# Block order, dot products, row gathers and one-hots moved in a two-layer hybrid trunk with expert retrieval

## The chip, the core and the metric

The program runs on one core of a Trainium2 chip. The metric is the device time of one execution in microseconds (us), smaller is better. The core has TensorE (matrix multiplication, PE in the rows), VectorE (DVE), ScalarE (ACT), GpSimd (POOL) and SyncE (SP), each with its own instruction stream in program order; ACT, POOL and SP also issue transfers to the 16 DMA engines.

## The reference, cut to what matters

Two layers run over 544 tokens (512 of a prompt, 32 of a running stream). Each layer has a mixer, then expert retrieval over 16384 single-neuron experts, then a small gated input. The change is in the retrieval alone:

```python
q = (xb @ wq).reshape(PEER_BLOCK, PEER_HEADS, 2, PEER_HALF)
s = jnp.einsum('thsc,hskc->thsk', q, keys)
top_s, top_i = lax.top_k(s, PEER_TOPK)
cand = top_s[:, :, 0, :, None] + top_s[:, :, 1, None, :]
best_s, best_c = lax.top_k(cand.reshape(..., 256), PEER_TOPK)
e = (i1 * N_KEYS + i2).reshape(PEER_BLOCK, 128)
gate = jax.nn.softmax(best_s, axis=-1)
hid = jnp.einsum('td,tkd->tk', xb, jnp.take(u, e, axis=0))
wgt = gate * jax.nn.gelu(hid)
return jnp.einsum('tk,tkd->td', wgt, jnp.take(v, e, axis=0))
```

So every token takes 128 experts (8 heads by 16): a dot product with a row of u each, gelu, the gate, and a weighted sum of rows of v.

## The kernel before

For 448 prompt tokens (64 to 511) the kernel computes all experts densely. The 16384 experts are 128 tiles of 128; for each tile TensorE multiplies it with the tokens (`hidden`, L792, 24 matmuls of 128x448 from a high and a low part of both factors), ScalarE takes the gelu and stores it to `expert_inputs` in memory. Afterwards the second stretch (`experts`, L862) loads the stored tile, multiplies it by a dense matrix of gates (`gate_matrix`, zero almost everywhere), and multiplies that with a tile of v, again 24 matmuls. Each tile needs a copy to a high part on ScalarE (`high`, L1088, line L1091) and a subtraction on VectorE (`low`, L1477, line L1480); a ring of four buffers holds them, and the copy for three tiles ahead stands behind `gelu` (L1093) on ScalarE.

The other 96 tokens (the first 64 of the prompt and the 32 of the stream) are done by gathering: 96 rounds, in each of which POOL gathers 128 rows of u (`fetch_u`, L534, 512 KB) into a ring of three buffers (`rows_u`), VectorE takes 128 dot products in one instruction (`dot`, L1584), and later POOL gathers rows of v (`fetch_v`) which VectorE adds with weights (`gather_add`, L1679).

The gates of the dense tokens come from the routing (`route`, L1511): VectorE sorts the scores of a block of tokens. There are five blocks, with the lanes of `LANES`: 128 tokens, 64 tokens, the 96 gathered ones, 128, 128. Hidden tiles run beside the routing; the calls `between` place a `low` at some points of the sort (`Pace`, L1566). The first two blocks' gates go to memory by 128 indirect additions on POOL each (`put`, L545), in groups of 16. The last two blocks' gates are made on chip: per token, a one-hot column of its first index and one of its second times the gate, and TensorE multiplies the two (`gates`, L831; four tokens a group, two groups a hidden tile). VectorE makes these columns in `hots` (L1626): eight TENSOR_SCALAR of 128x128 a group. ScalarE copies the result to `stage`, and in `save` (L1144) stores it in eight pieces of 1 MB each for a block.

The order is that of the program text on each engine, held together by semaphores. After 76 hidden tiles beside the routing come a first one-hot stretch of 16 tiles (`hot(0)`), 8 tiles beside the saves, a second one-hot stretch of 16 (`hot(1)`), and 12 last tiles beside the second saves. SP loads no tile of v until both puts, the saves and the stores have landed (L480 to L490). Of the 96 dots, 8 stand in the saves, 16 in the second one-hot stretch, 20 in the last tiles, and 52 between the first 26 expert tiles (`V_DOTS`); the additions follow from expert tile 31 on (`V_TILE`), one a tile. POOL's order is: first put, the moves of the gathered tokens' indices (L563, L566), second put, and from its fifth group on four gathers behind each group.

## Time and profile before

| | us |
|---|---|
| runs, median (lowest to highest) of 3 | 4819.28 (4813.86 to 4835.63) |
| the profiled execution, its own time | 4815.39 |
| its span, first to last instruction | 4813.4 |
| TensorE busy | 4036.0 (84%) |
| VectorE busy | 2763.9 (57%) |
| ScalarE busy | 1372.2 (29%) |
| GpSimd busy | 1494.6 (31%) |
| chain that ended last: expert matmuls, L872 | 21% of the span |
| chain: landing of gathered rows of u | 5% |
| chain: POOL's puts, L554 | 3% |

Shares over the whole span mix stages: read a stage by itself, and ask in it which wait ends last. The granted clock of TensorE was 0.908 on the mean, and 1.00 in the stretch of expert tiles that runs without a gap.

### The profile page before, as it was taken

How to read it: one execution, taken by the hardware profiler on the slowest of the kernel's cores; microseconds unless marked ns; L12 is line 12 of the kernel's file. 1: busy time of each engine (PE TensorE's matmuls, PEld its weight loads, DVE VectorE, ACT ScalarE, POOL GpSimd, SP SyncE). 2: the span in 40 equal slices, each digit the busy share in tenths (PEclk: the TensorE clock that was granted, in tenths of full speed). 3: DMA queues.
4: the chain of work that ended last, by engine and by line, in shares of the span. 5: the costliest groups of instructions: out<-in, count | busy, mean ns of one | idle time of the engine just before them, and what ended most of it. 6: DMA issues, size and time to landing. Idle time of an engine off the chain costs nothing.

```text
span 4813.4 us, 73468 instructions
## 1 busy us (share of the span) xinstructions
PE 4036.0 (84%) x25452; PEld 3649.7 (76%) x25452; DVE 2763.9 (57%) x5678; ACT 1372.2 (29%) x1956; POOL 1494.6 (31%) x994
## 2 busy tenths in 40 slices
PE   7757588988979689999886676888899697899997
PEld 7646488787968679999684565887789586799986
DVE  3364315787647577776234543167776475777752
ACT  3322023333423123333133220233334222233321
POOL 3100020677762342221031000207776713322210
PEclk9777699999989899999897777999999898999998
DMA  3400023555476999997224000235554778999961
GB/s 105 141 1 0 16 70 115 120 129 128 114 210 200 322 323 300 311 311 269 63 78 128 1 0 25 75 119 126 126 126 121 209 232 316 313 306 313 310 231 55
DMA packets 515455, 777.19 MB, mean 161 GB/s; under 512 B 87312, under 2 KB 399280, under 8 KB 514544
## 3 DMA queue, kind: packets, MB, share of 16 engines
q1 hardware_dynamic: 298544, 480.91, 31.7%
q0 software_dynamic: 113280, 202.36, 14.9%
q10 hardware_dynamic: 103488, 92.31, 5.6%
q8 instruction: 54, 0.88, 0.1%
q14 instruction: 89, 0.73, 0.0%
HBM read 654.77 MB, written 120.47 MB: 161 GB/s over the span
## 4 chain that ended last, share of the span: by engine, by line
PE 58%; DVE 19%; DMA 7%; issue 6%; POOL 3%; ACT 3%; DVEq 2%; ACTq 2%; SPq 0%; POOLq 0%
PE ps L872 21%; PE ps L631 10%; PE ps L799 9%; PE ps L604 6%; DMA m<-in_u,m 5%; POOL gate_matrix L554 3%; PE ps L639 2%; DVE m L1480 2%; DVE m L1507 2%; DVE m L1500 2%; DVE m L1495 2%; PE ps L837 1%; ACTq L1101 1%; PE ps L808 1%; PE ps L597 1%
## 5 line engine op out<-in xcount | busy, mean ns | idle before, releaser
L799 PE MATMUL ps<-m,m 128*128 128x448 f32 x6144 | 1316.1, 374 | 127.0 <-DVE m L1480 127.0
L799 PEld LDWEIGHTS ps<-m,m 128*128 128x128 f32 x6144 | 1176.4, 193 | 240.7 <-issue 136.6
L872 PE MATMUL ps<-m,m 128*128 128x448 f32 x6144 | 1269.7, 369 | 89.3 <-DVE m L1677 88.8
L872 PEld LDWEIGHTS ps<-m,m 128*128 128x128 f32 x6144 | 1162.2, 190 | 196.8 <-DVE m L1677 102.7
L554 POOL DMA_INDIRECT gate_matrix<-m,m x512 | 835.5, 1632 | 477.1 <-DVE m L1563 246.5
L1480 DVE TENSOR_TENSOR m<-m,m 128x1024 fp32r<-128x1024 f32 x512 | 623.5, 1220 | 515.9 <-ACT m L1091 488.0
L1091 ACT ACTIVATE m<-m 128x1024 fp32r<-128x1024 f32 x512 | 539.4, 1054 | 452.9 <-DMA m<-in_v 435.9
L631 PE MATMUL ps<-m,m 128*128 128x272 f32 x3648 | 461.3, 289 | 27.4 <-ACT m L938 27.4
L631 PEld LDWEIGHTS ps<-m,m 128*128 128x128 f32 x3648 | 460.6, 190 | 28.2 <-issue 28.2
L543 POOL DMA_INDIRECT m<-in_v,m x192 | 225.5, 1174 | 730.2 <-DVE m L1685 686.4
L516 POOL TENSOR_TENSOR m<-m,m 128x1024 fp32r<-128x1024 f32 x76 | 194.2, 2557 | 704.4 <-ACT m L943 704.4
L538 POOL DMA_INDIRECT m<-in_u,m x192 | 228.7, 1191 | 518.7 <-DVE m L1588 495.8
L1098 ACT ACTIVATE m<-ps 128x448 f32<-128x448 f32 x256 | 139.5, 545 | 832.3 <-PE ps L799 683.0
L1588 DVE SCALAR_TENSOR_TENSOR m<-m,m 128x1024 f32<-128x1024 f32 x192 | 234.0, 1223 | 234.0 <-DMA m<-in_u,m 232.5
L604 PE MATMUL ps<-m,m 128*128 128x272 f32 x1152 | 273.0, 401 | 77.5 <-DVEq L1457 56.1
L604 PEld LDWEIGHTS ps<-m,m 128*128 128x128 f32 x1152 | 223.9, 195 | 126.6 <-DVEq L1457 57.0
L1167 ACT ACTIVATE m<-m 128x448 fp32r<-128x448 f32 x256 | 148.3, 579 | 488.9 <-DVE m L1672 481.4
L1672 DVE TENSOR_TENSOR m<-m,m 128x448 f32<-128x448 f32 x256 | 159.8, 624 | 217.7 <-DMA m<-expert_inputs 216.5
L1685 DVE SCALAR_TENSOR_TENSOR m<-m,m,m 128x1024 f32<-128x1024 f32 x192 | 246.6, 1285 | 44.9 <-issue 44.9
L639 PE MATMUL ps<-m,m 128*128 128x290 f32 (+1 forms) x288 | 114.0, 571 | 145.4 <-DVE m L1342 63.3
L526 POOL DMA_DIRECT2D out_small<-m x2 | 1.4, 677 | 721.7 <-DVEq L1437 721.7
L639 PEld LDWEIGHTS ps<-m,m 128*128 128x128 f32 (+1 forms) x288 | 76.9, 274 | 181.5 <-issue 120.6
(224 smaller groups left out, 3650.7 us busy)
## 6 DMA issues: line engine op xcount, KB each, us to landing
m<-in_ut SPq DMA_DIRECT2D x256, 512.0 KB
m<-in_v SPq DMA_DIRECT2D x256, 512.0 KB
expert_inputs<-m ACTq DMA_DIRECT2D x256, 224.0 KB
m<-gate_matrix SPq DMA_DIRECT2D x256, 224.0 KB
m<-expert_inputs SPq DMA_DIRECT2D x256, 224.0 KB
gate_matrix<-m ACTq DMA_DIRECT2D x32, 1024.0 KB
gate_matrix<-m SPq DMA_DIRECT2D x2, 12288.0 KB, 40.8
m<-in_w_in SPq DMA_DIRECT2D x44, 512.0 KB, 3.8
```

Source lines behind the costliest of these rows:

```text
L538: pool.indirect_dma_start(rows_u[n % ROWS], None, u.rearrange("l e d -> (l e) d"), which(n)).then_inc(row_in[n % ROWS], 16)
L543: pool.indirect_dma_start(rows_v[n % ROWS], None, v.rearrange("l e d -> (l e) d"), which(n)).then_inc(row_in[n % ROWS], 16)
L554: pool.indirect_dma_start(gate_cells, bass.IndirectOffsetOnAxis(ap=cell, axis=0), gate[b][0:LANES[b], k:k + 1], None, compute_op=ALU.add). ...
L604: last = mm(ps[:, bank + a, 0:HALF], wslot[:, slot, k, :], rhs[:, n, a * HALF:(a + 1) * HALF], start=(n == 0), stop=(n == len(ks) - 1))
L631: last = mm(ps[:, 2 * j + a, 0:HALF], lhs[j][:, k, :], rhs[:, k, a * HALF:(a + 1) * HALF], start=(k + w == 0), stop=(k == KD - 1 and w == 2))
L639: last = mm(ps[:, 2 * n + a, 0:MH], lhs(n), rhs(n)[:, a * MH:(a + 1) * MH], start=True, stop=True)
L799: last = mm(ps[:, 4 + j, 0:DN], lhs[j][:, k, :], rhs[:, k, GA:SEQ], start=(k + w == 0), stop=(k == KD - 1 and w == 2))
L872: last = mm(ps[:, m, 0:DN], lhs[j][:, m, :], rhs[j], start=(first and n == 0), stop=(final and n == 2))
L1091: av(ring_hi[j], ring_raw[j], ACT.Copy).then_inc(ring_high, 1)
L1480: tt(ring_lo[j], ring_raw[j], ring_hi[j].bitcast(F32), ALU.subtract).then_inc(ring_low, 1)
L1588: stt(rows_u[n % ROWS], rows_u[n % ROWS], 1.0, xdec if n < DEC_R else xblk, ALU.mult, ALU.mult, accum_out=dhid[:, n:n + 1]).then_inc(row_u ...
L1685: stt(acc, rows_v[n % ROWS], dw[:, n:n + 1], acc, ALU.mult, ALU.add).then_inc(row_used, 1)
```

## The change

The blocks are routed in another order: 128 tokens, the 96 gathered ones, 64 tokens, 128, 128. All 96 dots stand ahead of the expert tiles: twelve in the last routing pass and its rest, two behind each `low` of the one-hot stretches, one a tile elsewhere. On POOL the second put begins with three gathers, and three gathers follow each four additions. The weighted additions are spread over 118 expert tiles from tile 8 on. The one-hots of a group are made by one TENSOR_TENSOR compare of 128x1024 on VectorE, and ScalarE multiplies the second ones by the gates, four ACTIVATE of 128x128 a group (`scaled`), ahead of the tile's gelu. The gelu of the gathered tokens' hidden values moves to the end of the hidden tiles. One semaphore is merged into another.

```diff
-LANES = [BLK, BLK - GA, GA + DEC, BLK, BLK]
+LANES = [BLK, GA + DEC, BLK - GA, BLK, BLK]
+PUT_I, GATHER_I = [0, 2], 1
 SPLIT = P // DEC
 DEC_R = P // SPLIT
 BLK_R = P // 2
 DOTS = DEC_R + BLK_R
 ROWS = 3
-V_DOTS = 52
-V_TILE = 31
+V_TILE = 8
+V_STEPS = 118
+DOT_TILE = QUADS_DEC * RING + (NB - 1) * QUADS_N * RING + 4
...
-        oneA = take(2 * GT * P, w_at).rearrange("p (s j n) -> p s j n", s=2, j=GT)
-        oneB = take(2 * GT * P, w_at + 2 * GT * P).rearrange("p (s j n) -> p s j n", s=2, j=GT)
+        one = take(4 * GT * P, w_at).rearrange("p (s w j n) -> p s w j n", s=2, w=2, j=GT)
...
+                        if b == 1 and k % 4 == 3:
+                            for i in range(ROWS + k // 4 * 3, min(ROWS + k // 4 * 3 + 3, DOTS)):
+                                fetch_u(i)
...
+                pool.wait_ge(dsel_in, L * (16 * (SPLIT + 2)) + 16 * (SPLIT + 2))
+                pool.wait_ge(sc_done, L * NBLK + NBLK)
+                passed(pool)
+                for n in range(ROWS):
+                    fetch_u(n)
                 for q in range(PH):
                     put(1, q)
-                    if q == PH // 2:
-                        pool.wait_ge(dsel_in, L * (16 * (SPLIT + 2)) + 16 * (SPLIT + 2))
-                        pool.wait_ge(sc_done, L * NBLK + NBLK)
-                        passed(pool)
-                    if q >= PH // 2:
-                        for n in range(4):
-                            fetch_u((q - PH // 2) * 4 + n)
-                for n in range(PH // 2 * 4, DOTS):
-                    fetch_u(n)
...
-                parts = [[(0, BLK, 2 * BLK)], [(0, GA, BLK)], [(0, 0, GA), (GA, SEQ, T)], [(0, 2 * BLK, 3 * BLK)], [(0, 3 * BLK, SEQ)]]
+                parts = [[(0, BLK, 2 * BLK)], [(0, 0, GA), (GA, SEQ, T)], [(0, GA, BLK)], [(0, 2 * BLK, 3 * BLK)], [(0, 3 * BLK, SEQ)]]
...
+                def scaled(b, g, k):
+
+                    act.wait_ge(eq_ready, L * GROUPS + b * (BLK // GT) + g * (2 * RING) + k + 1)
                     passed(act)
-                    av(sel[:, :, :], ps[:, 0, 0:3 * BLK].rearrange("p (w t) -> p w t", w=3), ACT.Copy).then_inc(selT_out, 1)
+                    for n in range(GT):
+                        t = k * GT + n
+                        last = av(one[:, k % 2, 1, n, :], one[:, k % 2, 1, n, :], ACT.Copy, scale=selq[:, 0, t:t + 1])
+                    last.then_inc(hot_ready, 1)
...
                 def hot(b):
                     with act.Fori(0, HOT_Q) as g:
                         for j in range(RING):
+                            scaled(b, g, 2 * j)
+                            scaled(b, g, 2 * j + 1)
                             gelu(g + HOT_0[b], j)
...
                     for j in range(RING):
                         gelu(g, j)
+                act.wait_ge(dhid_ready, L + 1)
+                av(dw, dhid, ACT.Gelu_apprx_tanh).then_inc(dhid_gelu, 1)
...
                             ahead(self.m + self.at // RING, self.at % RING)
+                            if self.m * RING + self.at >= DOT_TILE:
+                                dots(1)
...
+                def dots(count):
+                    for _ in range(min(count, DOTS - done[0])):
+                        dot(done[0])
+                        done[0] += 1
...
-                    for n in range(GT):
-                        t = k * GT + n
-                        ts(oneB[:, k % 2, n, :], iota, selq[:, 2, t:t + 1], selq[:, 0, t:t + 1], ALU.is_equal, ALU.mult)
-                        last = ts(oneA[:, k % 2, n, :], iota, selq[:, 1, t:t + 1], None, ALU.is_equal)
-                    last.then_inc(hot_ready, 1)
-
-                def load_hot(at):
-                    dve.drain()
-                    copy(selq, sel[:, :, at])
-                    dve.drain()
-
-                dve.wait_ge(selT_out, L * HOT_B + 1)
-                passed(dve)
-                with dve.Fori(0, HOT_Q) as g:
-                    load_hot(bass.ds(g * (2 * RING * GT), 2 * RING * GT))
-                    for j in range(RING):
-                        hots(0, g, 2 * j)
-                        hots(0, g, 2 * j + 1)
-                        ahead(g + HOT_0[0], j)
-                for n in range((HOT_0[1] - HOT_0[0] - HOT_Q) * RING):
-                    ahead(HOT_0[0] + HOT_Q + n // RING, n % RING)
-                    dot(n)
-                dve.wait_ge(selT_out, L * HOT_B + 2)
-                passed(dve)
-                early = (HOT_0[1] - HOT_0[0] - HOT_Q) * RING
-                for g in range(HOT_Q):
-                    load_hot(slice(g * (2 * RING * GT), (g + 1) * (2 * RING * GT)))
-                    for j in range(RING):
-                        hots(1, g, 2 * j)
-                        hots(1, g, 2 * j + 1)
-                        ahead(g + HOT_0[1], j)
-                        dot(early + g * RING + j)
-                early += HOT_Q * RING
+                    shape = [P, 2, GT, P]
+                    tt(one[:, k % 2], iota.unsqueeze(1).unsqueeze(1).to_broadcast(shape),
+                       selq[:, 1:3, k * GT:(k + 1) * GT].unsqueeze(3).to_broadcast(shape), ALU.is_equal).then_inc(eq_ready, 1)
+
+                def load_hot(b, g):
+
+                    if b + g > 0:
+                        dve.wait_ge(hot_ready, L * GROUPS + b * (BLK // GT) + g * (2 * RING))
+                        passed(dve)
+                    dve.drain()
+                    copy(selq, sel[:, :, g * (2 * RING * GT):(g + 1) * (2 * RING * GT)])
+                    dve.drain()
+
+                for b in range(HOT_B):
+                    dve.wait_ge(selT_out, L * HOT_B + b + 1)
+                    passed(dve)
+                    for g in range(HOT_Q):
+                        load_hot(b, g)
+                        for j in range(RING):
+                            hots(b, g, 2 * j)
+                            hots(b, g, 2 * j + 1)
+                            ahead(g + HOT_0[b], j)
+                            dots(2)
+                    if b == 0:
+                        for n in range((HOT_0[1] - HOT_0[0] - HOT_Q) * RING):
+                            ahead(HOT_0[0] + HOT_Q + n // RING, n % RING)
+                            dots(1)
                 left = (QUADS - QUADS_END) * RING
                 for n in range(left):
                     if n <= left - RING:
                         ahead(QUADS_END + n // RING, n % RING)
-                    for i in range(early + 2 * n, min(early + 2 * n + 2, DOTS - V_DOTS)):
-                        dot(i)
+                    dots(1)
+                dots(DOTS)
+                dve.drain()
+                dve.sem_inc(dhid_ready, 1)
+                dve.memset(xdec, 0.0)
+                dve.memset(xblk, 0.0)
...
-                    if 2 * t < V_DOTS:
-                        dot(DOTS - V_DOTS + 2 * t)
-                        dot(DOTS - V_DOTS + 2 * t + 1)
...
-                    if V_TILE <= t < V_TILE + DOTS:
-                        gather_add(t - V_TILE)
+                    for n in range(max(t - V_TILE, 0) * DOTS // V_STEPS, min(max(t + 1 - V_TILE, 0) * DOTS // V_STEPS, DOTS)):
+                        gather_add(n)
```

VectorE in the first one-hot stretch, before: the last compares of a tile (m_157, m_158 are the one-hot columns, m_53 the constants, m_140 the indices and gates), the low part, and the first tile and dot of the saves behind it (m_149 a gathered row).

```order
L1631 TENSOR_SCALAR m_158<-m_53,m_140 128x128
L1632 TENSOR_SCALAR m_157<-m_53,m_140 128x128
L1479 REGISTER_ALU
L1480 TENSOR_TENSOR m_113<-m_117,m_109 128x1024
L1642 REGISTER_ALU
L1642 COMPARE_AND_BRANCH
L1479 REGISTER_ALU
L1480 TENSOR_TENSOR m_114<-m_118,m_110 128x1024
```

After, from the start of that stretch:

```order
L1656 COPY m_140<-m_139 128x96
L1645 ISA
L1647 TENSOR_TENSOR m_157<-m_53,m_140 128x1024
L1645 REGISTER_ALU
L1647 TENSOR_TENSOR m_157<-m_53,m_140 128x1024
L1486 REGISTER_ALU
L1487 TENSOR_TENSOR m_114<-m_118,m_110 128x1024
L1595 REGISTER_ALU
L1597 SCALAR_TENSOR_TENSOR m_149,m_105<-m_149,m_103 128x1024
L1597 SCALAR_TENSOR_TENSOR m_150,m_105<-m_150,m_103 128x1024
```

Two compares of 128x1024 stand where sixteen stood, and two dots stand behind each low part, ahead of the next tile's compares.

ScalarE at the start of the loop over the first one-hot stretch, before: gelu, high part (m_110), store, copy of the one-hot product.

```order
L1098 ACTIVATE m_121<-ps 128x448
L1090 ISA
L1091 ACTIVATE m_110<-m_118 128x1024
L1100 ISA
L1101 ISA
L1101 DMA expert_inputs<-m_121 128x448
L1133 ISA
L1134 ISA
L1134 ACTIVATE m_125<-ps 128x128x4
```

After:

```order
L1137 ACT_TABLE_LOAD
L1137 ACTIVATE m_157<-m_157,m_140 128x128 x4
L1133 REGISTER_ALU
L1137 ACTIVATE m_157<-m_157,m_140 128x128 x4
L1097 ISA
L1098 ISA
L1099 ACT_TABLE_LOAD
L1099 ACTIVATE m_121<-ps 128x448
L1091 ISA
L1092 ACTIVATE m_110<-m_118 128x1024
L1101 ISA
```

The scalings of both groups stand ahead of the gelu, with a table load ahead of each of the two; the loop holds four tiles and runs four times.

POOL behind the first put (m_133, m_135), before: the moves of the indices (m_104), 80 additions of the second put (m_134, m_136), then the first gathers.

```order
L554 DMA gate_matrix<-m_133,m_135 7340032x1 x16
L563 DMA m_104<-m_153 32x2x32 x4
L566 DMA m_104<-m_153 64x2x64 x2
L550 REGISTER_ALU
L554 DMA gate_matrix<-m_134,m_136 7340032x1 x80
L571 ISA
L572 ISA
L538 DMA m_149<-in_u,m_104 128x1024
L538 DMA m_150<-in_u,m_104 128x1024
L538 DMA m_151<-in_u,m_104 128x1024
```

After:

```order
L556 DMA gate_matrix<-m_133,m_135 7340032x1 x16
L568 DMA m_104<-m_153 32x2x32 x4
L571 DMA m_104<-m_153 64x2x64 x2
L573 ISA
L574 ISA
L539 DMA m_149<-in_u,m_104 128x1024
L539 DMA m_150<-in_u,m_104 128x1024
L539 DMA m_151<-in_u,m_104 128x1024
L551 REGISTER_ALU
L556 DMA gate_matrix<-m_134,m_136 7340032x1 x4
L537 ISA
L539 DMA m_149<-in_u,m_104 128x1024
```

The first three gathers stand ahead of the second put, and three more behind each four of its additions.

## Rows read from the trace of the kernel before

**Rows 1.** A stretch of the first layer in each row; columns in its head
```profile
core 0: us, PE busy (x) PEld busy (x) DVE busy (x) ACT busy (x) POOL busy (x), PEclk, DMA share, GB/s
...
1223.00:1335.00 112.00, 108.73 (x638) 101.81 (x637) 80.67 (x279) 47.22 (x71) 77.17 (x53) 0.98 0.49 122
1335.00:1400.00 65.00, 50.31 (x242) 46.01 (x241) 25.39 (x43) 16.45 (x23) 40.05 (x27) 0.88 0.92 286
1400.00:1538.00 138.00, 106.23 (x600) 98.56 (x600) 90.49 (x287) 37.88 (x60) 58.10 (x45) 0.88 0.53 145
1538.00:1607.00 69.00, 61.15 (x291) 54.97 (x289) 34.53 (x48) 15.18 (x21) 20.53 (x19) 0.98 1.02 355
...
1625.00:1779.00 154.00, 126.35 (x577) 110.30 (x577) 111.54 (x170) 35.79 (x47) 64.93 (x48) 0.95 0.88 308
1779.00:2287.00 508.00, 507.66 (x2496) 470.06 (x2496) 365.20 (x416) 167.71 (x206) 112.01 (x98) 1.00 0.88 297
```

**Rows 2.** The expert matmuls, first layer: duration ns, first and last start
```profile
L872 PE MATMUL ps<-m,m x3072: 358/365/742, 1625.1 to 2286.3; 128*128 128x448 f32 x192
```

**Rows 3.** Instructions in order of time, first one-hot stretch: start, us, engine, line
```profile
1251.91 1.95 PE L837 MATMUL ps<-m,m 128*128 128x128 f32 x16
...
1252.11 0.54 ACT L1098 ACTIVATE m<-ps 128x448 f32<-128x448 f32 x1 [4.18 <-PE ps L799]
...
1252.55 1.05 ACT L1091 ACTIVATE m<-m 128x1024 fp32r<-128x1024 f32 x1
...
1253.63 1.23 DVE L1480 TENSOR_TENSOR m<-m,m 128x1024 fp32r<-128x1024 f32 x1 [1.61 <-ACT m L1091]
...
1258.56 1.96 PE L837 MATMUL ps<-m,m 128*128 128x128 f32 x16
...
1258.90 1.28 ACT L1098 ACT_TABLE_LOAD   x1 [4.32 <-PE ps L799]
```

**Rows 4.** Who waited for whom, second one-hot stretch: us in total, times, longest
```profile
DVE m L1588 <- DMA m<-in_u,m: 34.6, 2, 23.1
```

**Rows 5.** ScalarE: three with a scalar column in a row; groups without one
```profile
194.59 2.10 ACT L986 ACTIVATE m<-m,m 128x580 f32<-128x580 f32 x3
...
L996 ACT ACTIVATE m<-m 128x580 f32<-128x580 f32 x2 | 1.4, 686 | 0.0
...
L1110 ACT ACTIVATE m<-m 128x128 f32<-128x128 f32 x6 | 1.9, 310 | 0.1
```

**Rows 6.** VectorE's compare; POOL's puts; a put, a subtraction, a gather and its dot
```profile
L1545 DVE TENSOR_TENSOR m<-m,m x20: 2276/2284/2298, 820.1 to 3582.8; 128x2048 f32<-128x2048 f32 x12, 64x2048 f32<-64x2048 f32 x4, 96x2048 f32<-96x2048 f32 x4
...
L554 POOL DMA_INDIRECT gate_matrix<-m,m x512: 1395/1541/3390, 870.9 to 3842.0; - x171
...
1387.34 1.22 DVE L1480 TENSOR_TENSOR m<-m,m 128x1024 fp32r<-128x1024 f32 x1
...
1387.40 2.49 POOL L554 DMA_INDIRECT gate_matrix<-m,m  x1 [0.31 <-issue]
...
1456.96 0.99 POOL L538 DMA_INDIRECT m<-in_u,m  x1 [0.30 <-issue]
...
1461.80 1.22 DVE L1588 SCALAR_TENSOR_TENSOR m<-m,m 128x1024 f32<-128x1024 f32 x1 [11.53 <-DMA m<-in_u,m]
```

**Rows 7.** Routing: scores in the chain, POOL's second put, VectorE's low part
```profile
930.54 11.17 PE ps L808 x64
...
1032.91 3.57 PE ps L808 x32
...
1163.49 1.52 POOL L554 DMA_INDIRECT gate_matrix<-m,m  x1 [0.30 <-issue]
...
1165.89 1.22 DVE L1480 TENSOR_TENSOR m<-m,m 128x1024 fp32r<-128x1024 f32 x1
...
3546.28 1.52 POOL L554 DMA_INDIRECT gate_matrix<-m,m  x1 [0.30 <-issue]
...
3555.65 1.23 DVE L1480 TENSOR_TENSOR m<-m,m 128x1024 fp32r<-128x1024 f32 x1
```

More of the change, by code:

```diff
@@ L337, in trunk @@
         in_free = sem("in_free")
-        lam_abs, lam_exp, lam_u, lam_ln = (sem(n) for n in ("lam_abs", "lam_exp", "lam_u", "lam_ln"))
+        lam_abs, lam_exp, lam_ln = (sem(n) for n in ("lam_abs", "lam_exp", "lam_ln"))
         nsp_ready = sem("nsp_ready")
@@ L836, in gates @@
                     for j in range(GT):
-                        last = mm(ps[:, 2 + k % 2, j * P:(j + 1) * P], oneA[:, k % 2, j, :], oneB[:, k % 2, j, :],
+                        last = mm(ps[:, 2 + k % 2, j * P:(j + 1) * P], one[:, k % 2, 0, j, :], one[:, k % 2, 1, j, :],
                                   start=True, stop=True)
@@ L1172, in _ @@
                 high_w(0, RING - 1)
-                with act.Fori(1, V_TILE // RING) as e:
-                    for j in range(RING):
-                        high(e + QUADS, j)
-                        high_w(e, j)
-                act.wait_ge(dhid_ready, L + 1)
-                av(dw, dhid, ACT.Gelu_apprx_tanh).then_inc(dhid_gelu, 1)
-                with act.Fori(V_TILE // RING, QUADS) as e:
+                with act.Fori(1, QUADS) as e:
                     for j in range(RING):
@@ L1607, in early @@
                     def early():
-                        if b < PUT_B:
-                            soft(b, n, gate[b][0:n]).then_inc(place_ready, 1)
-                        elif b == PUT_B:
+                        if b in PUT_I:
+                            soft(b, n, gate[PUT_I.index(b)][0:n]).then_inc(place_ready, 1)
+                        elif b == GATHER_I:
                             soft(b, n, dsel[0:n, 0, :]).then_inc(dsel_ready, 1)
@@ L1615, in _ @@
                     route(i, LANES[i], pace, picked(i), early)
-                    if i < PUT_B:
+                    if i in PUT_I:
                         cells(i)
-                    elif i == PUT_B:
+                    elif i == GATHER_I:
                         m = LANES[i]
@@ L1648, in _ @@
-                for n in range((HOT_0[1] - HOT_0[0] - HOT_Q) * RING):
-                    ahead(HOT_0[0] + HOT_Q + n // RING, n % RING)
-                    dot(n)
-                dve.wait_ge(selT_out, L * HOT_B + 2)
-                passed(dve)
-                early = (HOT_0[1] - HOT_0[0] - HOT_Q) * RING
-                for g in range(HOT_Q):
-                    load_hot(slice(g * (2 * RING * GT), (g + 1) * (2 * RING * GT)))
-                    for j in range(RING):
-                        hots(1, g, 2 * j)
-                        hots(1, g, 2 * j + 1)
-                        ahead(g + HOT_0[1], j)
-                        dot(early + g * RING + j)
```

24 lines of the change are left out of this document (11 added, 13 removed).

## Prediction

> **What bounds the kernel now.** I read first the stretches of one layer [rows 1], cut where the chain of waits changes. A hidden tile or an expert tile is 24 matmuls, which TensorE does in 508 us / 104 = 4.88 us when nothing is late: the last row of [rows 1] is such a stretch, busy for 507.66 of 508 us. The routing ahead of these stretches is paced by VectorE's sorting. Then: first one-hot stretch (1223 to 1335), 16 tiles at 4.88 plus 8 short matmuls; the four saved quarters and the turn (1335 to 1400), 50.3 of 65 us busy, transfers at 0.92; the second one-hot stretch (1400 to 1538), only 106.2 of 138 busy; the last 12 tiles (1538 to 1607), transfers at 1.02 and 355 GB/s; 18 us until the first expert tile at 1625.1 [rows 2]; 24 expert tiles in 154 us, 6.4 us each; and 104 at full pace. So TensorE loses some 32 us in the second one-hot stretch and 154 - 24*4.88 = 37 us at the start of the experts. What ends both is the same: VectorE's dot products wait for gathered rows [rows 4], because the gathers stand behind the puts on POOL. The second layer repeats all this within some us.
>
> I call a one-hot period the time from one tile to the next. Before, it is 6.65 us in the first stretch: L837's matmuls start at 1251.91 and 1258.56 [rows 3], and TensorE sets it.
>
> The sum goes against the profiled execution, 4815.4 us (span 4813.4 and 2 around it); the median of the runs is 4819.3, 0.08% more, which I leave out. Half a per cent is about what a measurement can tell: 4795 to 4843 is no change.
>
> **Routing.** The order of the blocks is swapped: the scores with two pieces per query take 11.17 us instead of 3.57 [rows 7], and now stand one block earlier. That moves VectorE's pass behind them by 7.5 us, and with it the first put; the total of the blocks stays. POOL reached the second put at 1163.5 [rows 7]; now the moves of the indices are issued 7.5 us later, and the gathers behind them wait until they have landed, for which I take 2 us, under half of a gather's 4.84: 1173. A gathered row is usable 4.84 us after its issue (1456.96 to 1461.80 [rows 6]), so at 1178. The first dot stands behind the low part of 1165.89 [rows 7] and is due at 1167: it waits 11 us. In the second layer the same marks are 3546.3 and 3555.65, and the wait is 4 us. VectorE is the pace here, so the wait counts, and so do the six dots inside the pass, 1.15 each from start to start; the six behind it lie under TensorE's last tiles. **First layer +17, second +11: +28.** Bounds: +14 (no wait) to +40 (later landings).
>
> **The one-hots.** Sixteen compares of 128x128 a tile become two of 128x1024. Their nearest rows are the broadcast compare L1545, 2.28 for 2048, and the two-input subtraction, 1.23 for 1024 [rows 3, 6]: 1.15 each from start to start. Then ScalarE multiplies eight 128x128 pieces by a scalar column. L986 does 128x580 with such a column: three in 2.10, the last 0.76, so 0.67 from one to the next [rows 5]. From L996 and L1110 (0.686 for 580, 0.310 for 128) an element costs 0.83 ns [rows 5]; 128 columns are then 0.67 - 452*0.00083 = 0.30, four 1.2 us.
>
> These prices would fit under 6.65 us, were it not for the order. On ScalarE the scaling of tile j stands ahead of its gelu and of the copy that makes the high part; VectorE's low part waits for that copy; the two dots stand behind the low part, and the next compares behind the dots. That is a ring, and no other work fills it: gelu to copy 0.44, copy to low 1.08 (1252.11, 1252.55, 1253.63 [rows 3]), low 1.14, two dots 2.30, two compares 2.41 until ScalarE sees them, second scaling 1.2: 8.57. The copy of a quarter of sixteen tokens' columns adds 0.75 once in four tiles: **8.76 us.** In the first stretch ScalarE's loop now holds two table loads per four tiles (the order of ScalarE shows them), 1.28 each [rows 3], both in the ring: **9.42.** TensorE needs 6.65, so it waits 2 to 3 us a tile.
>
> Gathers can make it longer. POOL now does four puts and three gathers in turn. A put takes 1.40 at least [rows 6] and 0.30 to the next, a gather 0.94 to 0.99 and 0.30: 10.5 us for three rows, or 7.0 us for the two of a tile. But the put at 1387.40, begun just after a subtraction on VectorE (1387.34), took 2.49 [rows 6]: POOL seems to wait for the VectorE instruction with two inputs that runs. VectorE will run such ones for 5.8 of 8.8 us; half of an instruction lost in two thirds of the cases is +0.38, so four at 2.08 and three at 1.62, 13.2 us, 8.8 us a tile. A ring of three rows, filled in bursts, leaves some of that visible: I take 9.55 in the first stretch and 9.2 in the second. Of the 112 us of the first stretch [rows 1] the first tile takes 4.9 and the wait for its compares about 5, so fifteen periods took 102; now 143, +41. In the second it is 138 against 138, 0. The start of each costs a table load and a late dot, +2 a layer. **Two layers: +82 + 0 + 4 = +86.** Ends: 8.76 in both, and POOL at its worst, 10.6 (2.5 a put and 2.0 a gather with its gap).
>
> The Trainium skill ("SBUF — State Buffer", Who interferes with whom) says that a two-input tensor_tensor takes only the shared pair's read side, and infers that descriptor writing is therefore not held up, whereas tensor_scalar can lock POOL out. By that rule a put stays at 1.40; the row of 2.49 speaks against it for tensor_tensor, and 1.40 as the least of 512 puts, most of the second block's beside the compares of L1631, shows no lock from those. I go by the row; the rule is a rival below.
>
> **Saves and turn.** From 1335 to 1400 the transfers carry eight saved pieces (8.4 MB), eight tiles and their stores (6.0 MB). Eight gathered rows (4.2 MB) join, where before the dots waited for four. 18.6 MB at 355 GB/s [rows 1] are 52 us; ScalarE may scale only when the saves have landed: some 60 us against 65. **-5 a layer, -10**; ends -28 (TensorE's own 44 us) and +10.
>
> **Last tiles.** Before, POOL issued nineteen gathers here and 355 GB/s moved 24.5 MB [rows 1]; now nine to twelve gathers remain: 8.4 saves, 4.2 tiles, 2.7 stores and 4.7 rows are 20.0 MB, 56 us, so that TensorE's 58.6 are the longer: 60 against 68. The second put ends here: its last four puts stand behind row 95's gather, and that behind dot 92, some 15 us ahead of the end; SP's gate loads wait for it. With 9 us for these it is just in time. **-8 a layer, and 1 us at the expert loads: -18.**
>
> **Experts.** No dots remain, so 128 tiles go at 4.88, 625, plus 2: 627 against 661 [rows 2]. **-34 a layer, -68.** The row additions move to the front of this stretch and are spread: 96 in 118 tiles instead of one a tile; transfers need 1.41 MB a tile, 289 GB/s, where TensorE was already never late at 297 [rows 1]. VectorE: 2.3 low and weights, 1.6*0.81 additions, under 4.88.
>
> **The sum.** 28 + 86 - 10 - 18 - 68 = +18: 4833 us. I expect the gain at the experts to be given back in the first one-hot stretch.
>
> **Rivals.**
> - The transfers let go sooner. For: [rows 1] shows 1.02 only where saves and gathers meet, and fewer gathers meet the second saves. Then the turn is at 46 us (-28), the loads at 12 instead of 17 (-10), and the gathers keep up at 9.42 and 8.76 (-17): 4833 - 55 = 4778. Against: eight rows join the first saves.
> - The ring does not bind, because ScalarE or VectorE overlaps what I put in series, and TensorE stays the pace at 6.65: 30*2.9 + 30*2.55 = -163, 4670. Against: both engines run in program order.
> - POOL becomes the bound. Slower by one mechanism: each put and gather of the one-hot stretches meets a VectorE instruction, 15.9 us for three rows, 10.6 a tile: +32 and +42 for the two stretches, 4907. It decides from 14.1 us for a group, where a row comes later than the ring of 9.4 wants it. The row of 2.49 speaks for it, idle VectorE time of a third against it.
> - The experts stay bound by transfers, at 661, because the stores and saves still drain: +68, 4901. Against: the last row of [rows 1].
> - Puts are not held up by two-input instructions (9.42 and 8.76): -17, 4816. The skill's rule named above would give this.
>
> **How the numbers follow.** Forecast 4833 (own range 4800 to 4865) 0.40; transfers let go 0.20; TensorE's pace 0.06; POOL bound 0.14; experts unchanged 0.08; puts not held up 0.12. From these: faster 0.20 + 0.06 and a little of the forecast, 0.29; same 0.12 and some 0.24 of the forecast, 0.36; slower 0.14 + 0.08 and the forecast's upper end, 0.35. The range leaves out 0.06 below and the outer half of the slow rivals: 4770 to 4900.
>
> **What would show it.** Right: the first one-hot stretch has compares 8.8 to 9.7 apart, TensorE idle behind ScalarE's scaling; the expert tiles start at 4.88 at once; the first dot of the routing waits 11 and 4 us; no long waits for in_u in the second stretch. Wrong: a period near 6.65, or near 10.6 with VectorE waiting for in_u in most tiles; expert tiles still above 5.5 us.

## The result, and the profile after

The changed kernel takes 4896.53 us (median of 4 runs, 4883.17 to 4897.45), the kernel before 4823.64 beside it: a ratio of 1.0144, 95% interval 1.0113 to 1.0174. It is slower by 1.4%, and the interval is clear of 1. The profiled execution has a span of 4894.3 against 4813.4, so 80.9 us are to be found.

Here are the stretches of the first layer after, cut near the places of [rows 1]; the columns are those of the head line. The cuts are round numbers, some of them 4 us from a stretch's first matmul, so lengths are compared in the table further on.

```profile
core 0: us, PE busy (x) PEld busy (x) DVE busy (x) ACT busy (x) POOL busy (x), PEclk, DMA share, GB/s
...
1242.00:1397.00 155.00, 119.81 (x617) 106.77 (x618) 91.21 (x111) 86.32 (x198) 107.63 (x71) 0.90 0.59 176
1397.00:1457.00 60.00, 44.54 (x221) 40.55 (x219) 25.34 (x32) 13.87 (x20) 38.58 (x27) 0.90 1.06 353
1457.00:1606.00 149.00, 117.10 (x619) 104.49 (x620) 89.03 (x109) 76.31 (x191) 102.83 (x68) 0.91 0.62 184
1606.00:1692.00 86.00, 58.93 (x286) 53.01 (x285) 32.26 (x43) 19.44 (x28) 43.69 (x32) 0.87 0.95 316
1692.00:1850.00 158.00, 157.47 (x766) 145.83 (x767) 102.33 (x122) 51.91 (x64) 23.81 (x20) 0.98 0.78 256
```

The first one-hot stretch takes 155 us where it took 112, and TensorE, busy for 108.7 of 112 before, is now idle for 35. The saves (1397 to 1457) and the last tiles are no shorter by the table below, though the last tiles hold fewer dots. The experts have lost their slow start: TensorE is busy for 157.5 of the first 158 us.

To compare all kernels I cut each trace at the same six marks, the starts of the first and last one-hot matmul of each stretch and of the first and last expert matmul (of L838 and L873 here; of the lines that answer to them elsewhere). In us, first layer / second layer; "ahead" runs from the start, or from the first layer's last expert matmul:

| kernel | ahead | first one-hots | saves | second one-hots | last tiles, loads | experts |
|---|---|---|---|---|---|---|
| before | 1229.9 / 1331.7 | 105.5 / 106.0 | 60.7 / 61.0 | 141.9 / 141.6 | 87.1 / 86.5 | 661.2 / 660.5 |
| after | 1246.3 / 1353.4 | 150.5 / 150.8 | 63.8 / 63.2 | 144.7 / 145.2 | 87.2 / 87.0 | 624.8 / 636.6 |
| change | +16.4 / +21.7 | +45.0 / +44.8 | +3.1 / +2.2 | +2.7 / +3.6 | +0.1 / +0.5 | -36.4 / -23.9 |
| forecast | +17 / +11 | +43 / +43 | -5 / -5 | 0 / 0 | -9 / -9 | -34 / -34 |

The changes sum to 79.9, and 1.0 lies behind the experts. The gain at the experts came in the first layer and to two thirds in the second, and the one-hots took it back and more, as forecast; what was forecast for saves and last tiles did not come.

**The period of the one-hots.** Instructions in order of time, the fifth column the line; one tile of the first stretch after:

```profile
1263.70 2.45 ACT L1137 ACTIVATE m<-m,m 128x128 f32<-128x128 f32 x8 [3.84 <-DVE m L1647]
1265.04 0.97 PEld L838 LDWEIGHTS ps<-m 128*128 128x128 f32 x8 [1.80 <-ACT m L1137]
1265.04 2.33 PE L838 MATMUL ps<-m 128*128 128x128 f32 x16 [1.42 <-ACT m L1137]
1266.06 0.52 ACT L1099 ACTIVATE m<-ps 128x448 f32<-128x448 f32 x1
...
1266.48 1.04 ACT L1092 ACTIVATE m<-m 128x1024 fp32r<-128x1024 f32 x1
...
1267.56 1.23 DVE L1487 TENSOR_TENSOR m<-m,m 128x1024 fp32r<-128x1024 f32 x1 [2.84 <-issue]
...
1268.70 1.22 DVE L1597 SCALAR_TENSOR_TENSOR m<-m,m 128x1024 f32<-128x1024 f32 x1
...
1269.85 1.22 DVE L1597 SCALAR_TENSOR_TENSOR m<-m,m 128x1024 f32<-128x1024 f32 x1
...
1270.99 2.35 DVE L1647 TENSOR_TENSOR m<-m,m 128x1024 f32<-128x1024 f32 x2
1272.33 2.44 ACT L1137 ACTIVATE m<-m,m 128x128 f32<-128x128 f32 x8 [3.85 <-DVE m L1647]
```

Scaling at 1263.70, gelu, high part, low part at 1267.56, two dots, two compares at 1270.99, scaling at 1272.33: 8.63 us, and each step begins within 0.15 us of the end of the one before. The scaling starts at the first compare's end, not at the second's, but both groups are in the ring: 1.34 + 2.44 where the forecast had 2.41 + 1.2. TensorE waits 1.42 us ahead of L838. The forecast ring had 8.57.

In each of the four one-hot stretches of the changed kernel 8.63 us, to 0.01, is the least time from one tile's compares to the next, so the tile above is the ring with nothing else in it. The mean is 9.98 in the first stretch and 9.77 in the second: a tile with the two table loads takes 11.34, and others wait for the copy of the columns or for a row.

**Who waited**, first stretch after (us in total, times, longest):

```profile
ACT m L1137 <- DVE m L1647: 49.6, 12, 6.8
...
PE ps L838 <- ACT m L1137: 32.1, 15, 6.8
POOL m L539 <- DVE m L1597: 28.0, 7, 6.0
...
DVE m L1597 <- DMA m<-in_u,m: 6.5, 6, 1.5
```

Dots wait for rows for 6.5 us only; POOL waits four times as long for a dot to free a buffer. So the gathers are not the bound here, but they are close behind: with its puts at 1.81 on the mean, its gathers at 1.19 and 0.30 behind each, POOL needs 12.9 us for four puts and three gathers, or 8.6 us for the two rows of a tile.

### The profile page after: what moved, and what is told of

Same layout as the page of the kernel before. It is cut to its first block, busy times and chain, and to the rows that moved or that the text cites. A ratio compares the mean times of both kernels' runs of the same rounds, so it can differ in the third digit from the quotient of the medians.

```text
span 4894.3 us, 73222 instructions
## 1 busy us (share of the span) xinstructions
PE 4070.7 (83%) x25452; PEld 3664.3 (75%) x25452; DVE 2673.0 (55%) x4782; ACT 1534.5 (31%) x2476; POOL 1537.0 (31%) x994
## 4 chain that ended last, share of the span: by engine, by line
PE 54%; DVE 13%; POOL 10%; issue 8%; DMA 6%; ACT 5%; ACTq 3%; DVEq 2%; SPq 0%; POOLq 0%
PE ps L873 26%; PE ps L632 9%; POOL gate_matrix L556 9%; PE ps L605 6%; DMA m<-in_u,m 3%; PE ps L640 2%; ACTq L1102 2%; PE ps L800 2%; DVE m L1597 2%; DMA gate_matrix<-m,m 2%; ACT m L1137 1%; PE ps L598 1%; DVE m L1647 1%; PE ps L696 1%; ACT m L1092 1%
## 5 line engine op out<-in xcount | busy, mean ns | idle before, releaser
L873 PE MATMUL ps<-m,m 128*128 128x448 f32 x6144 | 1262.1, 367 | 48.8 <-DVE m L1692 48.8
L873 PEld LDWEIGHTS ps<-m,m 128*128 128x128 f32 x6144 | 1157.1, 188 | 153.8 <-DVE m L1692 49.6
L556 POOL DMA_INDIRECT gate_matrix<-m,m x512 | 879.2, 1717 | 474.0 <-DVE m L1570 261.6
L1487 DVE TENSOR_TENSOR m<-m,m 128x1024 fp32r<-128x1024 f32 x512 | 624.5, 1222 | 669.2 <-ACT m L1092 599.9
L605 PE MATMUL ps<-m,m 128*128 128x272 f32 x1152 | 273.3, 401 | 77.5 <-DVEq L1464 56.1
L838 PE MATMUL ps<-m 128*128 128x128 f32 x1024 | 173.3, 326 | 168.7 <-ACT m L1137 162.5
L838 PEld LDWEIGHTS ps<-m 128*128 128x128 f32 x1024 | 150.9, 228 | 200.5 <-ACT m L1137 193.5
L1137 ACT ACTIVATE m<-m,m 128x128 f32<-128x128 f32 x512 | 156.6, 388 | 245.4 <-DVE m L1647 233.7
```

The source lines that it names most:

```text
L556: pool.indirect_dma_start(gate_cells, bass.IndirectOffsetOnAxis(ap=cell, axis=0), gate[b][0:n, k:k + 1], None, compute_op=ALU.add).then_in ...
L605: last = mm(ps[:, bank + a, 0:HALF], wslot[:, slot, k, :], rhs[:, n, a * HALF:(a + 1) * HALF], start=(n == 0), stop=(n == len(ks) - 1))
L838: last = mm(ps[:, 2 + k % 2, j * P:(j + 1) * P], one[:, k % 2, 0, j, :], one[:, k % 2, 1, j, :], start=True, stop=True)
L873: last = mm(ps[:, m, 0:DN], lhs[j][:, m, :], rhs[j], start=(first and n == 0), stop=(final and n == 2))
L1487: tt(ring_lo[j], ring_raw[j], ring_hi[j].bitcast(F32), ALU.subtract).then_inc(ring_low, 1)
```

## Experiments: the one-hot period

In all diffs a line of "..." stands for what is left out. A stretch of the table, less some 2 us for its last tile's one-hot matmuls, is fifteen periods. Two numbers with "and" are the first and the second one-hot stretch of the first layer, where nothing else is said.

**Old compares in the changed kernel.** `scaled` and its calls go, `hots` is again that of before:

```diff
-                    tt(one[:, k % 2], iota..., ALU.is_equal).then_inc(eq_ready, 1)
+                    for n in range(GT):
+                        t = k * GT + n
+                        ts(oneB[:, k % 2, n, :], iota, selq[:, 2, t:t + 1], selq[:, 0, t:t + 1], ALU.is_equal, ALU.mult)
+                        last = ts(oneA[:, k % 2, n, :], iota, selq[:, 1, t:t + 1], None, ALU.is_equal)
+                    last.then_inc(hot_ready, 1)
```

> The changed kernel with the sixteen TENSOR_SCALAR compares of before in place of the two broadcast compares and the scaling on ScalarE; blocks, dots, gathers and additions stay as changed. Theory A (the one-hot period of the changed kernel, 9.9 and 9.5 us, is the chain scaling, gelu, high part, low part, two dots, two compares): without scaling the chain runs over two tiles (gelu to high 0.4, to low 1.1, low 1.1, dots 2.3, sixteen compares 3.7, one-hot matmuls 2, hidden 4.9: 15.5 per two tiles), so a period near 7.8 to 8.0, sixty periods 1.7 shorter: about 4896 - 105 = 4790. Theory B (POOL and the gathered rows set the period): compares of one input leave POOL its 1.40 a put, 7.1 us a tile, so 7.1 to 7.8 as well, but the same kernel must then show VectorE waiting for in_u in most tiles. Theory C (the one-hots are not the cause, the period is set by rows that land late): period stays over 9, 4880 or more.

Measured: 4840.40 us, ratio to before 1.0037 (1.0021 to 1.0052). The stretches take 135.6 and 140.0 (second layer 135.5 and 139.2): 15 us less in the first, 5 to 6 in the second, about 9 a tile. That is neither A's 7.8 nor C's 4880. The new one-hots cost some 56 us in this order, but two dots ahead of the compares keep the stretch long with either kind: VectorE waited 14.1 us for in_u here, and TensorE 23.6 for the compares.

**Dots behind the next compares.** New one-hots as changed; on VectorE only the order differs:

```diff
                             ahead(g + HOT_0[b], j)
+                            if n < HOT_Q * RING:
+                                hots(b, n // RING, n % RING * 2)
+                                hots(b, n // RING, n % RING * 2 + 1)
                             dots(2)
```

> The changed kernel; on VectorE the two dots of a tile stand behind the next tile's two compares instead of ahead of them. Theory A (the chain): the two dots leave it, 8.63 - 2.3 = 6.3 us, under TensorE's 6.7 to 7.0, and gathers become the bound: POOL needs about 13.2 us for three rows, 8.8 us a tile, so a period of 8.8 to 9.2 in place of 9.9 and 9.5 and 20 to 50 us less, about 4855. Where POOL is less held up, down to 7 us and 4740. Theory B (POOL and the rows set the period already): no change, 4890 to 4900.

Measured: 4833.83 us, 1.0011 (0.9991 to 1.0031), 63 us under the changed kernel. The stretches fell from 150.5 and 144.7 to 129.7 and 131.4 (second layer from 150.8 and 145.2 to 128.5 and 132.6), which is 8.4 to 8.7 a tile. That is the test of the ring: the same instructions in another order, and the ring no longer holds two dots. The least time from compares to compares is 6.33 us, that is 8.63 less two dots. What binds next is what A named, the rows; first stretch:

```profile
DVE m L1597 <- DMA m<-in_u,m: 28.9, 11, 6.7
...
POOL m L539 <- DVE m L1597: 10.7, 2, 5.7
```

28.9 us of waiting for rows in place of 6.5, and POOL waits 10.7 in place of 28.0: the two have changed places.

**No table loads in the loop.** One Gelu of 128x1 ahead of the loop over the first stretch, after which the loop's body has no ACT_TABLE_LOAD:

```diff
+                av(sel[:, 0, 0:1], epst[:, 1:2], ACT.Gelu_apprx_tanh)
+                act.drain()
                 turned(0)
                 hot(0)
```

> The changed kernel; one ACTIVATE Gelu of 128x1 ahead of the loop over the first one-hot stretch, so that the loop's body needs no table load. Theory A (the chain): the two loads of 1.28 us stand in the chain once in four tiles, and four times a layer they go: 4 x 2.57 = 10.3 us a layer, about 4896 - 20 = 4876, the second stretch unchanged. Theory B (POOL and the rows set the period): 0 to -5 us.

Measured: 4873.13 us, 1.0098 (1.0071 to 1.0124), 23 under the changed kernel. The first stretch takes 141.7 and 144.3 in the two layers, so -8.8 and -6.5 of the 10.3 expected; the second is nearly unchanged at 144.3 and 144.0. The loads stood in the ring, and part of their time went to the rows instead: VectorE waited for them 7.1 and 10.1 us in the first stretches, where it had been 6.5 and 7.2.

**New one-hots alone, in the kernel before.** `hots`, `scaled` and `load_hot` as changed, and the merged semaphore; all else as before.

```diff
+                            scaled(b, g, 2 * j)
+                            scaled(b, g, 2 * j + 1)
                             gelu(g + HOT_0[b], j)
```

> The kernel before with the new one-hots alone: two broadcast compares on VectorE and the scaling on ScalarE ahead of the gelu; blocks, dots, gathers and additions stay as before. Theory A (the chain): without dots it is 6.3 us and 0.2 for the copy of the columns and 0.65 for table loads in the first stretch, 7.2 in place of 6.65 to 6.9, +4 to +8 us a layer; in the second, one dot makes it 7.5, while waiting for rows gives 9.3 already, so 0: about 4819 + 12 = 4831. Theory B (the one-hots cost little, the dots do it): 4815 to 4825, the same. If scaling on ScalarE costs by itself, whatever stands behind: over 4850.

Measured: 4847.61 us, 1.0047 (1.0034 to 1.006). First stretch 110.0 in both layers (+4.6 and +4.0, 7.2 a tile, as the ring without dots gives), but the second 148.8 and 148.1, +6.9 and +6.5 where A had 0: one dot is in that ring. VectorE's waits for rows are still two, 30.4 us in all beside the 34.6 of [rows 4], and the ring comes on top of them, where A had taken them for a period of 9.3. The one-hots alone are a loss of 25 us. The compares of two tiles in a row, first in the first stretch (no dot), then in the second (one dot):

```profile
1265.34 2.35 DVE L1638 TENSOR_TENSOR m<-m,m 128x1024 f32<-128x1024 f32 x2
...
1271.69 2.35 DVE L1638 TENSOR_TENSOR m<-m,m 128x1024 f32<-128x1024 f32 x2
...
1531.09 2.36 DVE L1638 TENSOR_TENSOR m<-m,m 128x1024 f32<-128x1024 f32 x2
...
1538.58 2.36 DVE L1638 TENSOR_TENSOR m<-m,m 128x1024 f32<-128x1024 f32 x2
```

They are 6.35 and 7.49 apart, and 8.63 with two dots in the changed kernel: each dot in the ring is worth the 1.14 us that it takes from start to start.

**Old compares and the dots behind them.** Both edits above together.

```diff
+                                hots(b, n // RING, n % RING * 2)
+                                hots(b, n // RING, n % RING * 2 + 1)
                             dots(2)
```

> The changed kernel with the sixteen compares of before and, on VectorE, the two dots of a tile behind the next tile's compares: neither scaling nor dots stand between a low part and the one-hot matmuls. Theory A (what set the period in the first two runs on the one-hots was the order on VectorE: 8.98 and 9.3 us with the dots ahead of the compares): the chain is that of the kernel before, 6.9 us; VectorE needs 3.7 + 1.1 + 2.3 = 7.2; POOL is less held up by compares of one input, 7.1 to 7.7 a tile. Period 7.4 to 8.0, so 60 periods 1.4 us shorter than with the dots ahead: 4840 - 85 = 4755. Theory B (the rows arrive too late whatever the order, as with the dots moved behind the broadcast compares, 8.5 us): 8.5, 4840 - 40 = 4800, and VectorE waits for in_u by over 25 us in the first stretch.

Measured: 4816.95 us, 0.9993 (0.9973 to 1.0012). The stretches take 128.0 and 132.6 (second layer 131.4 and 127.0): 8.3 to 8.7 a tile, theory B's number, though VectorE waited for rows only 15.7 us of B's 25. POOL waited 19.4 for dots in the same stretch: both sides wait, so neither's own rate is the bound.

**Gathers singly.** On that kernel, a gather behind the second, third and fourth of four additions:

```diff
-                        if b == 1 and k % 4 == 3:
-                            for i in range(ROWS + k // 4 * 3, min(ROWS + k // 4 * 3 + 3, DOTS)):
+                        if b == 1:
+                            for i in range(ROWS + UPTO(k), min(ROWS + UPTO(k + 1), DOTS)):
                                 fetch_u(i)
```

(`UPTO(k)` is `k * 3 // 4`.)

> The kernel of the run with old compares and the dots behind them; on POOL a gather follows each of the second, third and fourth addition of four, instead of three gathers behind four additions. Theory A (8.5 us a tile there, since the rows come in bursts of three and the ring holds three: POOL waits for a free buffer, then four additions stand ahead of the next row while VectorE waits): with rows one by one the period falls to POOL's own 4 x 1.75 + 3 x 1.3 = 10.9 for three rows, 7.3 a tile, in both stretches: 60 periods 1.0 to 1.2 us shorter, 4817 - 65 = 4752. Theory B (the landing of a row, not POOL's order, sets it): no change, 4810 to 4825.

Measured: 4798.42 us, 0.9954 (0.9934 to 0.9974). The stretches take 125.7 and 128.1 (second layer 126.9 and 129.0), and VectorE waited 8.5 us for rows: the direction of A, under a third of its size by the medians, and the four stretches together 9 us shorter. So bursts of three rows into a ring of three may cost something, but 8.2 to 8.5 a tile is not 7.3. What else holds it is open; 11.0 us in this stretch POOL waited at the head of a group of sixteen additions for the group before to land, which the single order does not change.

## Experiments: the other stretches

**Additions ahead.** In the changed kernel the first four groups of three gathers follow seven additions each.

```diff
+AHEAD = [7 * n + 6 for n in range(4)] + [28 + 4 * n + 3 for n in range(25)]
...
-                        if b == 1 and k % 4 == 3:
+                        if b == 1 and k in AHEAD:
```

> The changed kernel; on POOL the first four groups of three gathers follow seven additions each in place of four, so the second put ends six rows earlier. Theory A (the loads of the expert tiles wait for the second put's last additions, which stand behind row 95's gather): in the profile of the changed kernel the last addition begins at 1672.0, the loads at 1675.2, while TensorE was done with its last tile near 1668: the 87 us from the last one-hot matmul to the first expert matmul become about 82, -10 in both layers: 4886. Theory B (the saves and stores end no sooner, so the loads go when they did): 4890 to 4900. A loss, if the gathers beside the routing come later: up to +10.

Measured: 4879.54 us, 1.0127 (1.0103 to 1.015), 17 under the changed kernel, which is not clear of the noise; in the two profiled executions 12 of 19 us are the experts of the second layer, which took 624 in place of 637 (the last section). By the stages, both layers: last tiles and loads 82.8 and 78.1 (-4.5, -8.9), second stretch 140.3 and 143.7 (-4.4, -1.5), but ahead of the one-hots +5.0 and +6.1. A holds for the stage: the end of the second put sets when the experts' loads go. In the changed kernel, last tiles, first layer:

```profile
1664.25 1.59 POOL L539 DMA_INDIRECT m<-in_u,m  x1 [3.30 <-DVE m L1597]
...
1672.00 1.39 POOL L556 DMA_INDIRECT gate_matrix<-m,m  x1 [0.30 <-issue]
...
1675.23 0.34 SPq L479 DMA_DIRECT2D m<-gate_matrix  x1
...
1692.53 7.81 PE L873 MATMUL ps<-m,m 128*128 128x448 f32 x26 [24.43 <-DVE m L1692]
```

Row 95's gather waits for a dot, four additions follow, the last at 1672.00, and the load of the gates goes 3.2 us later. TensorE has been idle for 24.4 us when the experts begin; before it was 18.4, and in this run it is 19.4 and 15.1.

**First dot two tiles later.**

```diff
-DOT_TILE = QUADS_DEC * RING + (NB - 1) * QUADS_N * RING + 4
+DOT_TILE = QUADS_DEC * RING + (NB - 1) * QUADS_N * RING + 6
```

> The changed kernel with the first dot of the last routing pass two tiles later; ten dots in place of twelve ahead of the one-hots. Theory A (the 11.2 us for which the first dot waits in both layers stand on VectorE's path and delay the one-hots by as much): -10 a layer ahead of the one-hots, and two dots more at the end, +1.5 each: 4896.5 - 17 = 4880. Theory B (the wait lies under TensorE's work): 0.

Measured: 4884.80 us, 1.014 (1.01 to 1.0181); the 12 us under the changed kernel are not clear of the noise. By the stages, both layers: ahead of the one-hots -10.2 and -12.9, so the first dot's wait was on the path. It came back in great part: saves +1.8 and +2.7, second stretch +3.4 and +1.5, last tiles +5.5 and +5.0.

**No dots in the saves.**

```diff
                             ahead(HOT_0[0] + HOT_Q + n // RING, n % RING)
-                            dots(1)
```

> The changed kernel without dots between the low parts of the eight tiles beside the first saves; the eight come at the end of the last tiles. Theory A (transfers bound the saves: 21.2 MB in 60 us at 353 GB/s): without eight rows 17 MB, 48 us, so the 65.5 us from the last one-hot matmul of the first stretch to the first of the second become 50 to 55; the eight rows come back in the last tiles, where transfers bound too, +12 to 18 us. In sum 4885 to 4905. Theory B (the saves are bound by something else, the stage's turn or ScalarE): 65 stays, and +12 to 18 at the end, 4920 and more.

Measured: 4942.24 us, 1.0249 (1.0225 to 1.0272). By the stages, both layers: saves 55.5 and 56.1, so -8.2 and -7.1 for eight rows less, where bytes alone would give -12; last tiles 115.2 and 117.0, +28 and +30, about twice what either theory had. At the end a row costs 3.5 to 3.7 us, since no tile is left to cover its gather, and the second put's last additions and the loads stand behind it.

**Together.** Old compares, dots behind them, gathers singly, seven additions to three gathers at first, first dot two tiles later, one Gelu ahead of the loop.

```diff
+UPTO = lambda k: k * 3 // 7 if k < 28 else 12 + (k - 28) * 3 // 4
```

> The same with the second put's first 28 additions denser (seven to three gathers, singly), the first dot two tiles later, and one Gelu ahead of the loop. If the gains of the single runs add up (ahead of the one-hots -10 a layer, last tiles -5 a layer, table loads -2 to -10 a layer): 4720 to 4735, clearly under the kernel before. If the moved dots come back in the last tiles, as they did when they alone were moved: 4740 to 4755.

Measured: 4773.68 us, 0.9901 (0.9884 to 0.9918), so faster than the kernel before by 1.0% and than the changed one by 2.4%. Ahead 1234.6 / 1340.4, first 126.2 / 124.1, saves 61.6 / 61.6, second 121.3 / 122.3, last 81.4 / 81.3, experts 624.5 / 624.9. The stretches are those of the profiled execution, 4746.22, which the second expectation holds; the median is above both. Against before, 36 us a layer come from the experts and 20 from the second one-hots, and 18 to 21 go back in the first. So the dots and additions of the change can be kept with a gain, without its one-hots and its order around them.

## Why the prediction was right, and where it was wrong

The forecast of 4833 us is 63 too low. The measured 4896.5 lies outside the likeliest case's own range, inside the stated one, 3.5 us from its upper end, and on the side that had a chance of 0.35. The range reached so far for the sake of two slow rivals, 4907 and 4901, neither of which came; so the mechanism at the one-hots and the experts is right, but that the number lies inside is luck. Against the profiled execution the forecast had +18, and it is +80.9. By its steps:

**The ring: right.** 8.63 us where 8.57 was forecast; eight scalings take 2.45, 0.31 each, where 0.30 was worked out; the table loads are there, and the run without them gives most of them back. The ring is 8.63, 7.49 and 6.35 us with two, one and no dots in it, and moving the two dots took 63 us off. The rival in which nothing binds but TensorE's pace falls by the same rows.

**The one-hot stretches: +96.1 in place of +86.** The first is +44.9 a layer for +43. The second was put at no change and is +2.7 and +3.6: there the dots still wait for rows, in the first layer for 10.4 us in all. The near balance is of unlike things: before, two waits for rows of 34.6 us [rows 4], now a ring that runs through all sixteen tiles.

**Routing: right in the first layer (+16.4 for +17), wrong in the second (+21.7 for +11).** The step that failed is "the wait is 4 us", taken from the lead of 9.4 us that the second put had over the low part in [rows 7]. The first dots of both layers after:

```profile
1167.99 1.03 POOL L539 DMA_INDIRECT m<-in_u,m  x1 [2.17 <-DMA m<-m]
...
1174.42 1.22 DVE L1597 SCALAR_TENSOR_TENSOR m<-m,m 128x1024 f32<-128x1024 f32 x1 [11.18 <-DMA m<-in_u,m]
```

```profile
3591.55 1.03 POOL L539 DMA_INDIRECT m<-in_u,m  x1 [2.16 <-DMA m<-m]
...
3598.00 1.23 DVE L1597 SCALAR_TENSOR_TENSOR m<-m,m 128x1024 f32<-128x1024 f32 x1 [11.21 <-DMA m<-in_u,m]
```

The gather stands 6.4 us ahead of its dot and the wait is 11.2 in both. A lead that an engine happened to have in one layer was taken for a property of that layer. This is 7 of the 11 us missed in the second layer; the rest is open. And the 11 us of the first layer are right by two errors that cancel: the gather goes 4.75 us after the dot is due, where 6 were forecast, and its row is usable after 6.4, where 4.84 were.

**Saves: wrong, +5 in place of -10.** The forecast counted eight rows, 18.6 MB. Eleven gathers were issued, since buffers that the dots free are filled again at once, and 21.2 MB at 353 GB/s are 60 us where the forecast had 52. ScalarE's first scaling behind the saves then waits 5.94 us for their landing, as forecast. The mechanism, transfers, is right, though not alone: taking eight rows out took 8 and 7 us off, and their bytes would be 12. The size was off by three rows.

**Last tiles and loads: wrong, +0.6 in place of -18, the largest miss.** The stage has two parts. From the last one-hot matmul to the end of TensorE's last tile it is 62.8 and 62.6 us, where it was 68.8 and 68.3: -6 a layer, and -8 was forecast. From there to the first expert matmul it is 24.4 us in both layers, where it was 18.4 and 18.2: +6 a layer, and -1 was forecast. So the step that failed is "with 9 us for these it is just in time". What SP waited for last ahead of the loads, before and after (us in total, times, longest):

```profile
SPq L402 <- DMA gate_matrix<-m: 27.8, 1, 27.8
```

```profile
SPq L403 <- DMA gate_matrix<-m,m: 28.8, 1, 28.8
```

Before, these are the saves, and the loads left at 1606.2, with TensorE done at 1606.7. After, they are the second put's additions, and the loads left at 1675.2 with TensorE done at 1668.1. The text saw the chain of row 95, dot and last additions, and gave it a cover that was not there; the run with the additions ahead takes 5.0 and 9.3 us off this second part, and in its first layer SP waits for no addition there.

The smaller miss is in "20.0 MB, 56 us", which took 355 GB/s. The transfers of the last tiles, after and before (packets, MB, share of 16 engines' time):

```profile
DMA packets 22077, 21.13 MB, mean 320 GB/s; under 512 B 1888, under 2 KB 19515, under 8 KB 22075
...
q0 software_dynamic: 3008, 6.30, 30.1%
```

```profile
DMA packets 21734, 24.51 MB, mean 355 GB/s; under 512 B 702, under 2 KB 18366, under 8 KB 21730
...
q0 software_dynamic: 2486, 9.08, 34.0%
```

POOL's queue took 30% of the time for 6.3 MB, where 9.1 MB of rows took 34%: the second put's additions now fall here, carry next to no bytes and still take engine time. The kernel before shows this by itself from 900 to 1165 us, where that queue carries additions and six small moves of indices:

```profile
q0 software_dynamic: 16896, 0.17, 16.0%
```

**Experts: -60.3 in place of -68.** The first tiles run at 4.9 us at once, as forecast; the line that answers to [rows 2], first layer (least, median, most ns, first and last start):

```profile
L873 PE MATMUL ps<-m,m x3072: 362/365/742, 1692.5 to 2317.3; 128*128 128x448 f32 x192
```

624.8 us, where 627 were forecast. The second layer took 636.6 without a gap, for a cause that is open (below).

**The rivals.** Transfers did not let go sooner. POOL did not become the bound in the changed kernel, but together with the rows it did as soon as the ring was opened: its 8.6 us a tile, above, lie just under the ring's 8.63. (The rival's 15.9 us for three rows left out the gap of 0.30 behind each put.) That puts are not held up by two-input instructions is refuted; POOL's additions in the first stretch (least, median, most ns) of the changed kernel, and of the kernel with old compares and the dots behind them:

```profile
L556 POOL DMA_INDIRECT gate_matrix<-m,m x39: 1393/1971/2489, 1245.2 to 1391.5; - x39
```

```profile
L557 POOL DMA_INDIRECT gate_matrix<-m,m x40: 1392/1454/2158, 1242.7 to 1369.8; - x40
```

The median is 1.97 us with two-input compares, and 1.45 where TENSOR_SCALAR makes the one-hots. The 2.08 in the sum holds the gap of 0.30, so it stands for a put of 1.78; the mean put took 1.81. Sorted by what VectorE does 0.15 us after a put's start, the puts of the changed kernel's first stretch take 1.42 us on the mean beside nothing (12 puts) and 2.01 beside a two-input instruction (26); before, it is 1.44 beside TENSOR_SCALAR (27) and 1.77 beside the subtraction (7). With the new one-hots alone, where no dot runs beside the puts, the median stays at 1.40 and the mean is 1.64: what counts is how much of the time such instructions run. The Trainium skill ("SBUF — State Buffer", Who interferes with whom) infers that a tensor_tensor leaves descriptor writing alone, though it lets a two-input instruction contend with what GpSimd reads; the measurement differs from the inference and decides.

## What to carry to other kernels

Where two engines hand work back and forth in program order, add up the whole round trip: here each part fitted under TensorE's 6.65 us, and the ring of them did not; here, moving filler work behind the step that the other engine waits for took as much off (63 us) as going back to the old instructions (56). Work that is moved forward out of a stage meets what is already there: ask of each receiving stage whether it is bound by transfers, and which issue comes last in it, because the next stage's loads can wait for that one. And count fetches by when their buffers come free, not by when their users run.

## What the runs showed of the hardware beyond that

At a granted clock of 1.00 (the higher of TensorE's two levels, 2.4 GHz) and without a gap, the 128 expert tiles took 624 us in some layers and 637 in others: one of each in the changed kernel, 637 in both layers of the run with the old compares, 624 in both with the old compares and the dots behind them. Two stretches of 100 us of the changed kernel, first and second layer:

```profile
2000.00:2100.00 100.00, 100.00 (x495) 92.69 (x494) 67.74 (x78) 33.33 (x41) 17.64 (x16) 1.00 0.88 290
```

```profile
4300.00:4400.00 100.00, 100.00 (x486) 90.83 (x485) 66.88 (x77) 33.12 (x41) 19.14 (x16) 1.00 0.85 284
```

495 matmuls against 486. TensorE waits for nothing in either. The difference is in every matmul (a median of 365 ns in the one layer, 368 in the other), not in a few late ones, and nothing else in the traces tells them apart; the cause is open. It is worth 12 to 13 us a layer, up to 25 for two, and hides differences of that size between single traces; that is why stretches are compared above and not spans. Whether it also changes from one execution of a kernel to the next is open.
